# DRAM layout of the two mLSTM intermediates in a hybrid trunk of S5, mLSTM and windowed attention

### Which function is being tuned?

```python
def mlstm_mixer(m_in, conv_w, conv_b, wq, wk, wv, wo, w_if, b_if, norm_g, skip):
    xc = jax.nn.silu(causal_conv(m_in, conv_w, conv_b))       # [1, 2048, 1024]
    q = jnp.einsum('blhd,hde->bhle', heads(xc), wq)
    k = jnp.einsum('blhd,hde->bhle', heads(xc), wk) * (M_HEAD_DIM ** -0.5)
    v = jnp.einsum('blhd,hde->bhle', heads(m_in), wv)
    o = jax.nn.sigmoid(jnp.einsum('blhd,hde->blhe', heads(m_in), wo))
    gates = jnp.concatenate([xc, m_in], axis=-1) @ w_if + b_if
    ...
    h = mlstm_cell(q, k, v, log_i, log_f)      # chunks of 128: C <- decay*C + sum_s w_s k_s v_s^T
    h = rmsnorm(o * h, norm_g) + skip * heads(xc)

def s5_mlstm_layer(hn, w_in, ...):
    s5_u, s5_z, m_in, m_z = jnp.split(hn @ w_in, ...)
    y_s5 = s5_mixer(s5_u, ...) * silu(s5_z)
    y_m = mlstm_mixer(m_in, ...) * silu(m_z)
    return jnp.concatenate([y_s5, y_m], axis=-1) @ w_out
```

### What was edited?

Both intermediates get a DRAM layout of chunk, partition, feature block, time. A chunk of 128 tokens is then one contiguous block of 512 KB with 4 KB for each partition, where it was 1024 rows of 512 bytes. A store of 512 tokens of one feature block is 512 rows of 512 bytes, where it was 128 rows of 2 KB. The load of the last 384 tokens of xc becomes three loads of a chunk each; that of a piece of m becomes three as well, and the semaphore counts follow.

```diff
-    m.m_d = dram("m_d", [D, SEQ])
-    m.xc_d = dram("xc_d", [D, SEQ])
+    m.m_d = dram("m_d", [SEQ // MC, P, KC, MC])
+    m.xc_d = dram("xc_d", [SEQ // MC, P, KC, MC])
...
-                    act.dma_start(m.m_d.rearrange("(t p) (b n) -> t p b n", p=P, b=NB)[i, :, b],
-                                  mb[b][:, 3:3 + BT]).then_inc(m_out[b], 16)
+                    act.dma_start(m.m_d.rearrange("(b c) p k t -> k b p c t", b=NB)[i, b],
+                                  mb[b][:, 3:3 + BT].rearrange("p (c t) -> p c t", t=MC)).then_inc(m_out[b], 16)
...
-                    act.dma_start(m.xc_d.rearrange("(t p) (b n) -> t p b n", p=P, b=NB)[i, :, b], xst[b]).then_inc(xc_out[b], 16)
+                    act.dma_start(m.xc_d.rearrange("(b c) p k t -> k b p c t", b=NB)[i, b],
+                                  xst[b].rearrange("p (c t) -> p c t", t=MC)).then_inc(xc_out[b], 16)
...
-    queue.dma_start(m.min[c % 2][:], m.m_d.rearrange("(k p) (c t) -> c p k t", p=P, t=MC)[c]).then_inc(m.m_chunk_in[c % 2], 16)
+    queue.dma_start(m.min[c % 2][:], m.m_d[c]).then_inc(m.m_chunk_in[c % 2], 16)
...
-    queue.dma_start(m.xin[c % 2][:], m.xc_d.rearrange("(k p) (c t) -> c p k t", p=P, t=MC)[c]).then_inc(m.x_chunk_in[c % 2], 16)
+    queue.dma_start(m.xin[c % 2][:], m.xc_d[c]).then_inc(m.x_chunk_in[c % 2], 16)
...
-        own = lambda d_: d_.rearrange("(k p) t -> p k t", p=P)[:, :, T0:]
-
         def own_piece(queue, j):
-            queue.dma_start(mraw[j % 2][:], own(m.m_d)[:, 2 * j:2 * j + 2]).then_inc(m_in[j], 16)
+            for c in range(NT):
+                queue.dma_start(mraw[j % 2][:, :, c * MC:(c + 1) * MC], m.m_d[PC + c, :, 2 * j:2 * j + 2]).then_inc(m_in[j], 16)
...
-                pool.dma_start(xraw, own(m.xc_d)).then_inc(x_in, 16)
+                for c in range(NT):
+                    pool.dma_start(xraw[:, :, c * MC:(c + 1) * MC], m.xc_d[PC + c]).then_inc(x_in, 16)
...
-                        act.wait_ge(arrived, 16)
+                        act.wait_ge(arrived, 16 * NT)
...
-                load_x = lambda c: sp.dma_start(xs[c], own(m.xc_d)[PC + c]).then_inc(x_in[c], 16)
+                load_x = lambda c: sp.dma_start(xs[c], m.xc_d[PC + c]).then_inc(x_in[c], 16)
```

More of the change, by code:

```diff
@@ L2261, in cell @@
         step = Tally(m.sem("x_step"))
-        own = lambda d_: d_.rearrange("(k p) (c t) -> c p k t", p=P, t=MC)
         col = lambda c, q, h: m.gcol[:, PC + c, q, h:h + 1]
```

### What did one profiled run look like?

How to read it: one execution, slowest core, us unless ns; L and a number is a source line. 1 busy time by engine, 2 the same in 40 slices (tenths; PEclk the granted TensorE clock), 3 DMA queues, 4 the chain that set the end, 5 groups by cost and what they waited for, 6 DMA issues and landing times. The chain is left out here.

```text
span 1198.9 us, 16388 instructions; the slowest of 8 cores (1184.4 to 1198.9 us)
## 1 busy us (share of the span) xinstructions
PE 1039.4 (87%) x5757; PEld 834.1 (70%) x5757; DVE 775.2 (65%) x1486; ACT 474.5 (40%) x982; POOL 372.7 (31%) x539
## 2 busy tenths in 40 slices
PE   2579998999998999999996769867889896999577
PEld 1257887888787777777773768756778675897445
DVE  6765466655782987777786686655446666537574
ACT  3467451232222233332333365335333444651562
POOL 0400011345655777777773311111101100000130
PEclk9689999999998999999997879988889889899689
DMA  7970634364555655665646586799434422451003
GB/s 241 310 227 27 130 91 118 106 157 134 137 149 155 175 163 158 175 177 160 177 144 209 167 245 154 178 234 255 112 96 116 133 95 89 144 173 36 1 19 88
DMA packets 186002, 175.32 MB, mean 146 GB/s; under 512 B 58248, under 2 KB 151808, under 8 KB 184768
## 3 DMA queue, kind: packets, MB, share of 16 engines
q1 hardware_dynamic: 145088, 117.48, 36.2%
q10 hardware_dynamic: 36288, 39.35, 10.5%
q0 software_dynamic: 4544, 17.44, 5.9%
HBM read 132.73 MB, written 41.51 MB: 145 GB/s over the span
## 5 line engine op out<-in xcount | busy, mean ns | idle before, releaser
L1013 PE MATMUL pg<-hT,w_hl 128*128 128x512 f32 (+1 forms) x384 | 150.6, 392 | 10.8 <-DVE w_hl L896 6.6
L1015 PE MATMUL pg<-hT,w_hl 128*128 128x512 f32 (+1 forms) x384 | 145.1, 378 | 0.0
L1014 PE MATMUL pg<-hT,w_hl 128*128 128x512 f32 (+1 forms) x384 | 144.9, 377 | 0.0
L1126 PE MATMUL p_bank<-hT,w_hl 128*128 128x512 f32 x256 | 104.9, 410 | 3.4 <-PEq L621 3.4
L1127 PE MATMUL p_bank<-hT,w_hl 128*128 128x512 f32 x256 | 101.3, 396 | 0.0
L1128 PE MATMUL p_bank<-hT,w_hl 128*128 128x512 f32 x256 | 100.7, 393 | 0.0
L1687 DVE TENSOR_TENSOR slab_parts<-slab_raw,slab_parts 128x1024 fp32r<-128x1024 f32 (+1 forms) x80 | 74.1, 955 | 38.5 <-ACT slab_parts L1680 38.1
L1741 POOL DMA_DIRECT2D ada_and_rows<-in_ada_w x64 | 33.1, 523 | 201.3 <-DVE ada_and_rows L1749 148.1
L1013 PEld LDWEIGHTS pg<-hT,w_hl 128*128 128x128 f32 x384 | 73.6, 192 | 26.3 <-issue 8.2
L896 DVE TENSOR_TENSOR w_hl<-w_raw,w_hl 128x512 fp32r<-128x512 f32 x48 | 37.7, 805 | 83.6 <-ACT w_hl L691 83.2
L1015 PEld LDWEIGHTS pg<-hT,w_hl 128*128 128x128 f32 x384 | 73.4, 191 | 10.8
(11 more groups left out here) (575 smaller groups left out, 2603.3 us busy)
## 6 DMA issues: line engine op xcount, KB each, us to landing
w_raw<-in_ev_w_in SPq DMA_DIRECT2D x50, 256.0 KB, 4.2
ada_and_rows<-in_ada_w POOLq DMA_DIRECT2D x64, 192.0 KB, 6.3
arena<-in_ada_w SPq DMA_DIRECT2D x8, 1024.0 KB, 20.4
u_d<-stage ACTq DMA_DIRECT2D x32, 256.0 KB, 3.5
s5w_d<-gate_sums ACTq DMA_DIRECT2D x32, 256.0 KB, 3.7
s_region<-u_d SPq DMA_DIRECT2D x64, 128.0 KB
s_wt<-s5w_d SPq DMA_DIRECT2D x32, 256.0 KB
m_d<-m_blk ACTq DMA_DIRECT2D x32, 256.0 KB, 4.5
```

Of the source, the lines that this page charges most:

```text
L1013: nc.tensor.matmul(out, w[:, 0, k, :], x[:, 0, k, :], start=(k == 0), stop=False)
L1014: nc.tensor.matmul(out, w[:, 0, k, :], x[:, 1, k, :], start=False, stop=False)
L1015: last = nc.tensor.matmul(out, w[:, 1, k, :], x[:, 0, k, :], start=False, stop=(k == KC - 1))
L1126: nc.tensor.matmul(out, w(0, k), x(0, k), start=(k == 0), stop=False)
```

### How long did it take before?

| | before |
|---|---|
| time, median of 3 runs | 1203.7 us (1197.46 to 1228.94) |
| the profiled execution's own time | 1200.7 us |
| its span on the slowest core | 1198.9 us |
| cores' spans | 1184.4 to 1198.9 us |
| TensorE, VectorE, ScalarE, GpSimd busy | 87%, 65%, 40%, 31% |
| DMA packets | 186002, 175.32 MB |
| of these under 512 B, under 2 KB | 58248, 151808 |
| store of `m_d`, of `xc_d` | 32 each, 256 KB, 4.5 us to landing |
| load of a chunk of `m_d`, of `xc_d` | 13 each, 512 KB, 8.7 and 10.9 us to landing |
| load of the core's own part of `xc_d` | 1536 KB, 11.8 us to landing |
| load of the core's own part of `m_d` | 4 of 384 KB, 10.5 us to landing |

### What was expected?

The prediction took TensorE as the bound where the change acts, except the prefix stage, with DMA engines 93% busy. Its terms, -10.5 + 1 + 3 = -6.5 us from 1203.7 us, gave about 1197 us, range 1184 to 1209 us.

### Did it help?

The kernel now needs 1.1% less time.

The changed kernel took 1191.7 us (median of 10 runs), the kernel before 1202.9 us (median of 10 runs on the same chip). The ratio is 0.9893 with a 95% interval of 0.9862 to 0.9924, or 12.9 us less (9.1 to 16.6 us). The profiled execution after took 1188.6 us, with a span of 1186.8 us on core 4, the slowest in this profile as in the one before.

The account below looks back on a forecast made before the run.

Parts of the forecast that it names:

- What bounds the kernel while the intermediates are written: TensorE: From 405 to 655 us TensorE was taken as the bound, busy 244.2 of 250 us, DMA engines only 59%.
- The stores were to cost 1 us: Writing the intermediates: four times as many packets, with engines at 59% and nothing on TensorE waiting, plus 1 us.
- The prefix stage was to give back 10.5 us: Prefix stage: chunk waits nearly vanish, about 4 us return as waits for VectorE, minus 10.5 us.
- the 14.7 us of waits for chunks: Prefix stage: TensorE waits 12.1 us for chunks of xc and 2.6 us for m, both expected to nearly vanish.
- 4 us of new waits for VectorE: Prefix stage: about 4 us return as waits for VectorE, which has to empty the transposed banks.
- the stage's low rate: Prefix stage: 229 GB/s per busy engine time against 307 at 655 to 700 us, 512 byte rows the likely cause.
- The loads of the core's own part were to cost 3 us: Before the dense products: 512 byte pieces instead of 1.5 KB rows land a fifth later on 18.0 us, plus 3 us.
- a wait of 18.0 us: Before the dense products, ScalarE already stands 18.0 us for the first load of the core's own part.
- the sum: Whole kernel: -10.5 us prefix stage, +1 us stores, +3 us own loads, together -6.5 us.

### Why was the prediction right, and where its steps were off?

The main cause of the measured 12.9 us is the size of the pieces in which the prefix stage reads its chunks. With only those loads changed the prefix stage took 110.5 us, as with the whole change (111.2 us) and against 121.9 us before. With the whole change but rows of 512 bytes, each chunk still contiguous in DRAM, it took 121.5 us and the kernel was as slow as before (ratio 0.9994, 0.9939 to 1.0050). With only the chunk loads changed (these and three more of xc in the next stage) the kernel took 1184.1 us, a ratio of 0.9837 (0.9759 to 0.9916).

The forecast was 1197 us, 6.5 us less than before; 1191.7 us was measured, within its range of 1184 to 1209 us, but with twice the forecast gain. Its steps:

- **What bounds the kernel while the intermediates are written: TensorE. Right.** The stores were to cost 1 us. The store stage measured 264.8 us against 263.6 with the whole change, and 263.9 us with the stores changed alone, where the kernel's ratio was 1.0012 (0.9954 to 1.0071). Four times as many packets did not matter where the DMA engines' share was 0.60 and TensorE was busy 261 of 265 us.
- **The prefix stage was to give back 10.5 us. It gave 10.7 us as a mean over the cores, but not by the forecast's parts.** The forecast let the 14.7 us of waits for chunks nearly vanish and took 4 us of new waits for VectorE off again. As means of all cores, the waits for chunks fell from 13.6 to 5.1 us (8.5 us less), those for VectorE rose from 5.6 to 7.5 us (1.9 us more), and TensorE's busy time for the same matmuls fell from 101.5 to 97.4 us (4.1 us less): together 10.7 us. Two steps failed, and that their errors nearly cancelled was luck: the waits fell by about two thirds only, and the clock was left out.
- **Why the waits did not vanish.** The forecast took the stage's low rate (229 GB/s per busy share, against 307 in a stretch with larger pieces, a quarter less) as the cost of 512 byte rows. This was right in size. On core 4 the chunks' own packets of 512 bytes took a mean of 36.1 ns before, and those of 4096 bytes 211 ns after. Eight small ones take 288 ns, so a large one saves 27%. From the first issue of a chunk to the last landing the load queue's share of the engines went from 68.6% of 115.9 us to 58.4% of 103.7 us, that is from 79.5 to 60.5 us per engine. Small rows also held up SyncE, which issues these loads: the 26 issues took 28.0 us of its time before, 10.8 us after and 25.5 us with rows of 512 bytes in the new order. Which of the two, packets or issues, made the waits is not separated by any run. The step that failed is the one from cheaper bytes to waits that vanish. TensorE frees the chunk buffers sooner, the same bytes are asked for in less time beside the 7.3 MB that GpSimd's queue loads there, and the DMA engines stay full. These are the stretches 800 to 820 and 820 to 840 us of core 4 after the change, with a DMA share of 1.04 and 0.99 (before, 1.05 and 1.06). The columns are the stretch and its length in us, then the busy us (and instructions) of TensorE's matmuls, its weight loads, VectorE, ScalarE and GpSimd, then TensorE's granted clock, the DMA share and GB/s:

```profile
800.00:820.00 20.00, 17.41 (x131) 14.71 (x132) 14.59 (x25) 12.11 (x27) 4.16 (x8) 1.00 1.04 299
820.00:840.00 20.00, 16.24 (x114) 13.88 (x113) 11.13 (x19) 8.09 (x19) 4.16 (x8) 0.91 0.99 276
```

  A share over 1 is possible because it adds up the times of packets, which overlap on an engine; so these times hold some waiting for one another. By the Trainium skill, "DMA: Bandwidth & Descriptors", section "Why small descriptors are slow (HBM only)", each packet costs some 3 cycles beside one for each 32 bytes; an estimate from that is 152 against 131 cycles for 4 KB, or 14% saved, about half of the 27% measured. The table "Specifications" on that page of the Trainium skill counts 512 bytes as enough for the full rate; here such packets moved 14.2 bytes per ns against 19.4, and the measurement decides.
- **Why TensorE's busy time fell.** The matmuls are the same, and busy time times mean granted clock is the same too: 101.5 us at 0.92 before, 97.4 us at 0.95 after, and between 93.0 and 93.6 us as a product in all six kernels. So it is the clock. Each wait for a chunk is a gap for TensorE. The first line below is the kernel before, the second the one after, at the same place on core 4. The columns are those above:

```profile
780.00:800.00 20.00, 11.03 (x64) 8.94 (x64) 10.26 (x15) 5.69 (x12) 3.10 (x6) 0.78 1.13 231
```

```profile
780.00:800.00 20.00, 16.86 (x118) 14.32 (x115) 14.48 (x23) 10.12 (x19) 3.16 (x7) 0.91 1.03 270
```

  Before, TensorE was busy 11.0 of these 20 us, at a mean granted clock of 0.78, a mixture of its two levels of 2.4 and 1.2 GHz; after, 16.9 us at 0.91. The profiles with 12.9 to 15.3 us of waits for chunks had a mean clock of 0.91 to 0.93 in the stage, those with 5.1 and 5.9 us had 0.95 and 0.96. It does not hold for every stretch: before the change TensorE was busy 21.8 of 22.5 us at a clock of 0.85 (860.0 to 882.5 us on core 4). The Trainium skill, "TensorE: Matmul & The Clock Gate", section "What's actually happening", says that the array's clock is gated by how busy it has lately been, and the comparison of the six profiles agrees. So with 8.5 us of waits taken away came 4.1 us of clock, about half a microsecond for each; that the waits caused all of it is argued and not tested by itself.
- **The loads of the core's own part were to cost 3 us, as their smaller pieces would land a fifth later on a wait of 18.0 us (which is 3.6 us, taken as 3). The size was about right, the reason was not.** The stage grew from 90.6 to 93.3 us, with 1.5 us more of TensorE's waits for ScalarE and 0.8 us more for VectorE. With the own loads changed alone it took 92.7 us, with a ratio of 1.0029 (0.9979 to 1.0079). The smaller pieces did not make the bytes dearer: the 3 MB moved in 768 packets of 4096 bytes that took a mean of 231 ns on core 4, or 17.7 bytes per ns, where the packets of 4608 bytes on GpSimd's queue before took 271 ns, or 17.0. What grew is the time that GpSimd takes to issue: nine loads instead of three, 7.0 us instead of 2.3. But ScalarE waited 19.7 instead of 18.0 us for the first of them on core 4, and as a mean over the cores only 16.8 instead of 16.3 us. That the issues set the 2 to 3 us is argued from the timeline and was not tested by itself.
- **What the sum lacked.** The three stages of the sum give 10.7 - 2.7 - 1.2 = 6.8 us, close to the forecast's 6.5 us, while 12.9 us were measured (9.1 at the low end of the interval). The two profiles put the rest in code that the change does not touch: 2.0 us before the first store (381.7 to 379.7 us) and 2.6 us in the tail (175.7 to 173.1 us). Together that is 11.4 us, and the cores' mean span fell by 11.5 us (1194.1 to 1182.5 us). In the tail the mean granted clock was 0.83 before and 0.86 after, with the same work. Core 2 shows it with the same 908 matmuls, first before and then after:

```profile
1012.90:1191.70 178.80, 155.70 (x908) 125.15 (x908) 95.65 (x226) 81.08 (x198) 15.16 (x8) 0.79 0.25 71
```

```profile
1007.10:1179.80 172.70, 147.96 (x908) 119.28 (x908) 95.59 (x226) 80.97 (x198) 15.16 (x8) 0.86 0.26 74
```

  The tail was as short, 172.3 and 172.6 us, in two kernels that gained nothing, and one of these took 382.5 us to the first store. So this part is rather one execution of the kernel before that was long there than a gain. It explains the profiles and not the medians: how the 2 to 6 us that 6.8 us lack of the measured 9.1 (low end) or 12.9 us come about stays open.

### What carries over to other kernels?

When two stages share an array in DRAM, give the large contiguous rows to the stage in which TensorE waits for its loads, and the small rows to the one in which nothing waits for the stores. Size the gain from the durations of the two packet sizes and not from the number of packets, and take them from the crowded stage itself: the chunks' packets gave 27% for 512 bytes to 4 KB, while means over the whole load queue of the kernel before (32.8 ns and 218 ns), which mix crowded and quiet stretches, would have given 17%. Do not count cheaper transfers as vanished waits while the DMA engines stay full; then add what the clock may give back where the waits are gaps on TensorE. Splitting one load into several on a queue where an issue takes 0.7 to 0.9 us puts that time in front of whoever waits for the last; here the stage with such loads was some 2 us longer.

### What did the runs show of the hardware that was not expected?

- That a chunk's 1024 rows lay 8 KB apart or next to one another made no difference (ratio 0.9994, 0.9939 to 1.0050; landing 11.2 against 10.9 us for xc). The size of a row did.
- On the queue that GpSimd drives, pieces of 512 bytes on the SBUF side did not show as packets of 512 bytes: the own loads of 3 MB appear as 768 packets of 4096 bytes after the change. Before, with rows of 1536 bytes in DRAM, most appear as packets of 4608 bytes, three rows each. So the number of packets on that queue does not tell the number of pieces.
- A packet of 2 KB of the stores took a mean of 85.3 ns before, and one of 512 bytes 27.3 ns after, so four of them 109 ns. The extra 12 us for each engine changed nothing measurable on the kernel.
- A DMA issue on SyncE took longer with small rows: a median of 1062 ns for a chunk of xc in 1024 rows of 512 bytes, and 378 ns in 128 rows of 4 KB (core 4).
